# Two residual norms at a block boundary: token sums of output and residual, one pass to the next input, two units side by side

## The diff under test

- Both mean squares of a boundary are formed while the output is still coming. With `x' = x + r*g*y`, where `r` is the inverse root of `y`, the sum of `x'*x'` is the sum of `x*x`, plus `2*r` times the sum of `g*y*x`, plus `r*r` times the sum of `g*g*y*y`. ScalarE squares each output tile out of PSUM; matmuls with the tile as weights and two columns (1 and `g*g`) give the two sums as one column for each 128 tokens. VectorE forms `g*y*x` of each tile and adds them up; two sets of matmuls by a column of twos sum that.
- `root_y` and `root_x` work on columns of 4 numbers for each partition.
- VectorE then makes addition, new `x` and scaled chunk in one pass of three operations for each chunk (`blend`); ScalarE makes the high part (in boundary 1 also the shift), GpSimd all low parts.
- `twin` takes the first two units after a boundary together, by a list of (unit, chunk), and their weights are split by rows. The loop of the up projection on TensorE starts at its second round; in the other engines it starts at the first.
- The end has only `root_y`; `finish` shares the additions between VectorE and GpSimd.

```diff
+TWIN_ORDER = ((0, 0), (1, 0), (0, 1), (0, 2), (1, 1), (0, 3), (0, 4), (1, 2), (0, 5), (0, 6), (1, 3), (0, 7),
+              (1, 4), (1, 5), (1, 6), (1, 7))
...
-        def residual(n, nxt, between=()):
-            out = [("warm", WARM), ("norm", n), ("warm", WARM), ("resid", n), *between] + [("squares", nxt, k) for k in range(KD)]
-            return out + [("warm", WARM), ("norm", nxt), ("warm", WARM), ("apply", nxt)]
...
+        def stage(n):
...
+            for d in range(d0, d1):
+                k, ends, last = 2 * ((d - d0) // per), (d - d0) % per == per - 1, d == d1 - 1
+                out += [("seg", d, 0)] + late
+                late = []
+                if ends:
+                    out += [("square", n, k), ("evac_y", n, k)]
+                if last:
+                    nk = unit_source(d)[1]
+                    out += [("seg", d, 1, 0, nk - 2), ("sums", n, k), ("seg", d, 1, nk - 2, nk), ("square", n, k + 1)]
+                    return out
+                out += [("seg", d, 1)]
+                if ends:
+                    out += [("square", n, k + 1), ("evac_y", n, k + 1)]
+                    late = [("sums", n, k), ("sums", n, k + 1)]
+                if d + 2 < D_END:
+                    out += [("split", d + 2)]
...
+        def boundary(n, nxt):
+
+            v = STAGE[n][1] - 1
+            return [("cross_sums", n, 0), ("sums", n, KD - 1), ("cross_sums", n, 1), ("split", v + 2, 0),
+                    ("root_y", n), ("warm", 4, v + 1), ("spread_y", n), ("root_x", n), ("warm", 2, v + 1), ("spread_x", n),
+                    ("evac_y", n, KD - 1), ("split", v + 2, 1), ("warm", 8, v + 1), ("blend", n, nxt)]
...
 # GpSimd
+            def blend(n, nxt):
                 for k in range(KD):
+                    pool.wait_ge(h_hi, KD * SPLITS[nxt] + k + 1)
+                    pool.tensor_tensor(hL[:, k, :], dl[:, k % 4, :], hH[:, k, :].bitcast(F32), ALU.subtract
+                                       ).then_inc(h_lo[k % 2], 1)
...
 # ScalarE
+            def root_y(n):
+                b = RESID[n] + 1
+                sc.wait_ge(ss_added, KD * (SQUARED[n] + 1))
+                sc.activation(std_y_t, ps[:, 5, 0:4 * TT].rearrange("p (t i) -> p t i", i=4)[:, :, 0], ACT.Sqrt,
+                              bias=eps, scale=1.0 / D).then_inc(std_y, 1)
+                sc.wait_ge(ry_ready, b)
+                for t in range(TT):
+                    ins = sc.activation(nt[:, 0, t * P:(t + 1) * P], ident, ACT.Identity, scale=ry_t[:, t:t + 1])
+                ins.then_inc(diag_y, 1)
...
 # VectorE
+            def square(n, k):
...
+                ve.wait_ge(sq_ready, KD * SQUARED[n] + k + 1)
+                t = cross_acc[:] if k == 0 else prod[:, k % 2, :]
+                ve.scalar_tensor_tensor(out=t, in0=psum_of(n, k), scalar=post_gains[n][:, k:k + 1], in1=xT[:, k, :],
+                                        op0=ALU.mult, op1=ALU.mult).then_inc(crossed, 1)
...
+            def blend(n, nxt):
+
+                b = RESID[n]
+                ve.wait_ge(ry_spread, b + 1)
+                for k in range(KD + 2):
+                    if k < KD:
...
+                        ve.scalar_tensor_tensor(out=ps[:, 5 + 2 * (k % 2), :], in0=outputs[n][:, k, :], scalar=post_gains[n][:, k:k + 1],
+                                                in1=ps[:, 4, :], op0=ALU.mult, op1=ALU.mult).then_inc(mix_ready, 1)
+                    i = k - 1
+                    if 0 <= i < KD:
+                        ve.wait_ge(mix_ready, KD * b + i + 1)
+                        ve.tensor_tensor(xT[:, i, :], xT[:, i, :], ps[:, 5 + 2 * (i % 2), :], ALU.add).then_inc(x_added[0], 1)
+                    i = k - 2
+                    if 0 <= i < KD:
+                        ve.wait_ge(x_added[0], KD * b + i + 1)
+                        if i == 0:
+                            ve.wait_ge(rx_spread, b + 1)
+                        if i >= 4:
+                            wait_h(ve, nxt, i - 4)
+                        ve.scalar_tensor_tensor(out=dl[:, i % 4, :], in0=xT[:, i, :], scalar=gains[nxt][:, i:i + 1],
+                                                in1=ps[:, 6, :], op0=ALU.mult, op1=ALU.mult).then_inc(scaled, 1)
...
 # TensorE
+            def sums(n, k):
...
+                for t in range(TT):
+                    out, cols = (ps[:, 5, 4 * t:4 * t + 1], ones[:, 0:1]) if n == N_POSTF2 else (ps[:, 5, 4 * t:4 * t + 2], sum_cols[n][:, k, :])
+                    mm = pe.matmul(out, sq[:, k % 2, t * P:(t + 1) * P], cols, start=(k == 0 and t == 0), stop=(k == KD - 1 and t == TT - 1))
+                mm.then_inc(ss_added, 1)
...
+            def twin(d0):
...
+                for w, k in TWIN_ORDER:
+                    d = d0 + w
...
+                    if w == 0:
+                        wait_h(pe, nxt, k)
+                    for m in range(2):
+                        cols = slice(m * P, (m + 1) * P)
+                        mm = product(ps[:, 2 * w + m, :], (WH[:, w, k, cols], WL[:, w, k, cols]),
+                                     (hH[:, k, :], hL[:, k, :]), k == 0, k == KD - 1)
...
             def up(f):
...
-                with pe.Fori(0, FF_PAIRS) as j:
+                twin(d0)
+                with pe.Fori(1, FF_PAIRS) as j:
```

More of the change, by code:

```diff
@@ L284, in build @@
         spread_lo = [sem("spread_lo_dve"), sem("spread_lo_act"), sem("spread_lo_pool")]
+        crossed = sem("crossed")
+        cross_added = sem("cross_added")
+        cross_summed = sem("cross_summed")
+        weights_ready = sem("weights_ready")
+        std_y = sem("std_y")
+        ry_ready = sem("ry_ready")
+        diag_y = sem("diag_y")
+        ry_spread = sem("ry_spread")
+        mix_ready = sem("mix_ready")
+        ssx_ready = sem("ssx_ready")
+        std_x = sem("std_x")
+        rx_ready = sem("rx_ready")
+        diag_x = sem("diag_x")
+        rx_spread = sem("rx_spread")
         delta_ready = sem("delta_ready")
-        x_added = [sem("x_added_pool"), sem("x_added_dve")]
+        x_added = [sem("x_added_dve"), sem("x_added_pool")]
         rope_done = sem("rope_done")
@@ L442, in with_squares @@
                     out += [("bias_rows",)]
-            return out + late
-        def residual(n, nxt, between=()):
-            out = [("warm", WARM), ("norm", n), ("warm", WARM), ("resid", n), *between] + [("squares", nxt, k) for k in range(KD)]
-            return out + [("warm", WARM), ("norm", nxt), ("warm", WARM), ("apply", nxt)]
-        steps += with_squares(D_OUT, D_UP1, 1, N_POST1) + residual(N_POST1, N_PREF1) + [("up", 0)]
-        steps += with_squares(D_DOWN1, D_IN2, 4, N_POSTF1) + residual(N_POSTF1, N_PRE2)
+        def boundary(n, nxt):
[3 more added lines that the diff above has]
+                    ("evac_y", n, KD - 1), ("split", v + 2, 1), ("warm", 8, v + 1), ("blend", n, nxt)]
+        steps += stage(N_POST1) + boundary(N_POST1, N_PREF1) + [("up", 0)]
+        steps += stage(N_POSTF1) + boundary(N_POSTF1, N_PRE2)
         for d in range(D_IN2, D_BR0):
-            steps += [("seg", d, 0), ("seg", d, 1), ("evac_in2", d), ("split", d + 2)]
+            steps += [("twin", d)] if d == D_IN2 else [("seg", d, 0), ("seg", d, 1)] if d > D_IN2 + 1 else []
+            steps += [("evac_in2", d), ("split", d + 2)]
             if d == D_IN2 + 6:
@@ L504, in build @@
                 steps += [("merge", step[1] - D_BR2 - 1), ("merge", step[1] - D_BR2)]
-        steps += with_squares(D_OUT2, D_UP2, 1, N_POST2) + residual(N_POST2, N_PREF2) + [("up", 1)]
-        steps += with_squares(D_DOWN2, D_END, 4, N_POSTF2) + [("norm", N_POSTF2), ("resid", N_POSTF2)]
+        steps += stage(N_POST2) + boundary(N_POST2, N_PREF2) + [("up", 1)]
+        steps += stage(N_POSTF2) + [("sums", N_POSTF2, KD - 1), ("root_y", N_POSTF2), ("warm", 4, D_END), ("spread_y", N_POSTF2),
+                                    ("evac_y", N_POSTF2, KD - 1), ("finish",)]
         def by_residue(t):
@@ L532, in walk, with psum_of @@
                     f(*step[1:])
[L534 to L542, removed]
+        outputs = {N_POST1: y1, N_POSTF1: yff, N_POST2: y2, N_POSTF2: yff}
+        post_gains = {N_POST1: colA[:, 1, :], N_POSTF1: colA[:, 3, :], N_POST2: v("g_post_mix_2", 0, 8),
+                      N_POSTF2: v("g_post_ffn_2", 0, 8)}
+        sum_cols = {N_POST1: small[:, 0:16].rearrange("p (k i) -> p k i", i=2),
+                    N_POSTF1: small[:, 24:40].rearrange("p (k i) -> p k i", i=2),
+                    N_POST2: small[:, 0:16].rearrange("p (k i) -> p k i", i=2)}
+        two, eps = small[:, 57:58], small[:, 58:59]
+        std_x_t, rx_t, std_y_t, ry_t, ssx = (small[:, c:c + 4] for c in (40, 44, 48, 52, 60))
+        def psum_of(n, k):
+            d, m = output_tile(n, k)
+            return ps[:, 2 * pair_of(d) + m, :]
         def banks(d):
@@ L623, in _, with cut @@
         def _(pool):
-            def cut(d):
+            def cut(d, part=None):
                 nk = split_chunks(d)
+                if d in BY_ROWS:
```

(144 more changed lines are left out.)

111 lines of the change are left out of this document (57 added, 54 removed).

## The computation

```python
def rms_norm(x, g):
    y = x * lax.rsqrt(jnp.mean(x * x, axis=-1, keepdims=True) + 1e-6)
    return y * g

# first block (512 tokens, 1024 features)
x = x + gt_m * rms_norm(y, g_post_mix)            # y = mixing(...) @ w_out
h = rms_norm(x, g_pre_ffn) * (1.0 + sc_f) + sh_f  # boundary 1
y = conv_ffn(h, w_up, conv_w, conv_b, w_down)
x = x + gt_f * rms_norm(y, g_post_ffn)
# second block
h = rms_norm(x, g_pre_mix_2)                      # boundary 2
...
x = x + rms_norm(merged @ w_out_2, g_post_mix_2)
h = rms_norm(x, g_pre_ffn_2)                      # boundary 3
...
x = x + rms_norm(f @ w_down_2, g_post_ffn_2)      # the end of the kernel
```

## Where the time went without the edit

| | us |
|---|---|
| median of 3 runs | 1746.24 (1745.93 to 1752.27) |
| the profiled execution, own time | 1747.59 |
| its span | 1745.8 |
| TensorE busy | 1598.2 (92%) |
| GpSimd, ScalarE, VectorE busy | 725.5, 670.8, 609.9 |
| granted TensorE clock, 1320 to 1350 us (boundary 3) | 0.89 |
| the same, 1350 to 1400 us (products after it) | 1.00 |
| ScalarE begins to read the kernel's last product | 1722.89 |

### Profiler output for the unedited kernel

The page is one execution under the profiler, slowest core; times in us unless marked ns, Lnnn a source line. Parts: engine busy times, 40 slices in busy tenths (PEclk is TensorE's granted clock), DMA queues, the critical chain, the costliest instruction groups (busy, mean ns, idle before and its releaser), DMA issues.

```text
span 1745.8 us, 19842 instructions
## 1 busy us (share of the span) xinstructions
PE 1598.2 (92%) x7636; PEld 1261.4 (72%) x7636; DVE 609.9 (35%) x939; ACT 670.8 (38%) x996; POOL 725.5 (42%) x616
## 2 busy tenths in 40 slices
PE   7899648699999999899988898999998999999995
PEld 4699535478888888678865567787776888887874
DVE  3664372433333200324024331242305455554002
ACT  2532441354444322332233444453323555554231
POOL 0465101344444544444421136344534455555452
PEclk8999877899999999999998999999999999999998
DMA  8553202412222223212411123222321222222321
GB/s 354 190 222 144 73 1 48 113 48 96 96 96 96 84 85 94 100 39 83 145 48 37 37 78 116 73 73 84 108 74 49 69 85 90 94 96 84 97 85 48
DMA packets 27145, 162.78 MB, mean 93 GB/s; under 512 B 3240, under 2 KB 3368, under 8 KB 12360
## 3 DMA queue, kind: packets, MB, share of 16 engines
q1 hardware_dynamic: 23616, 151.01, 25.2%
q10 hardware_dynamic: 3464, 10.88, 2.4%
HBM read 157.15 MB, written 4.72 MB: 93 GB/s over the span
## 4 chain that ended last, share of the span: by engine, by line
PE 67%; DVE 9%; issue 9%; POOL 8%; ACT 3%; DMA 3%; POOLq 0%; SPq 0%; DVEq 0%; ACTq 0%
PE ps L1445 58%; POOL WL L664 6%; PE ps L1426 2%; DMA adaw<-w_ada_dram 2%; PE ps L1648 1%; DMA raw<-w_up_dram 1%; PE ps L1662 1%; DVE dl L1131 1%; PE ps L1675 1%; DVE nt L1107 1%; DVE xT L1137 1%; PE ps L1433 1%; DVE S L1367 1%; ACT S L829 1%; POOL WL L630 1%
## 5 line engine op out<-in xcount | busy, mean ns | idle before, releaser
L630 POOL TENSOR_TENSOR WL<-raw,WH 128x512 fp32r<-128x512 f32 (+2 forms) x368 | 399.1, 1113 | 671.7 <-ACT WH L739 671.6
L1445 PE MATMUL ps<-hH,WH 128*128 128x512 f32 x1136 | 458.1, 403 | 10.8 <-DVE hL L1123 5.6
L1445 PE MATMUL ps<-hL,WH 128*128 128x512 f32 x1136 | 451.3, 397 | 0.0
L1445 PE MATMUL ps<-hH,WL 128*128 128x512 f32 x1136 | 451.2, 397 | 0.0
L664 POOL TENSOR_TENSOR WL<-raw,WH 128x512 fp32r<-128x512 f32 x176 | 247.2, 1435 | 247.8 <-ACT WH L861 247.8
L1445 PEld LDWEIGHTS ps<-hH,WH 128*128 128x128 f32 x1136 | 215.0, 189 | 68.7 <-issue 14.7
L739 ACT ACTIVATE WH<-raw 128x1024 fp32r<-128x1024 f32 (+3 forms) x184 | 160.2, 896 | 248.5 <-PE ps L1445 232.0
L1445 PEld LDWEIGHTS ps<-hH,WL 128*128 128x128 f32 x1136 | 214.9, 189 | 52.2
L1445 PEld LDWEIGHTS ps<-hL,WH 128*128 128x128 f32 x1136 | 214.8, 189 | 49.9 <-issue 0.5
L1445 PE MATMUL ps<-hidH,WH 128*128 128x512 f32 x352 | 139.6, 397 | 1.1 <-POOL WL L664 1.1
L1445 PE MATMUL ps<-hidH,WL 128*128 128x512 f32 x352 | 137.1, 390 | 0.0
(11 more groups left out here) (230 smaller groups left out, 2269.0 us busy)
## 6 DMA issues: line engine op xcount, KB each, us to landing
raw<-w_up_dram SPq DMA_DIRECT2D x44, 1024.0 KB, 4.9
raw<-w_in_dram SPq DMA_DIRECT2D x36, 1024.0 KB, 4.9
adaw<-w_ada_dram SPq DMA_DIRECT2D x20, 1024.0 KB, 7.1
raw<-w_down_dram SPq DMA_DIRECT2D x16, 768.0 KB, 4.1
raw<-w_down_dram SPq DMA_DIRECT2D x16, 640.0 KB, 3.9
adap<-w_ada_dram SPq DMA_DIRECT2D x4, 1024.0 KB, 18.3
xT<-x_dram ACTq DMA_DIRECT2D x2, 2048.0 KB, 11.2
raw<-w_mem_kv_dram SPq DMA_DIRECT2D x4, 1024.0 KB, 4.8
```

The source lines that it names most:

```text
L630: pool.tensor_tensor(WL[:, d % 2, ks, cols], raw[:, d % 2, ks, cols], WH[:, d % 2, ks, cols].bitcast(F32), ALU.subtract).then_inc(lo_done, 1)
L1445: mm = pe.matmul(out, lhs[x], rhs[y], start=(first and i == 0), stop=(last and i == 2))
```

## On the chip

Faster: a run takes 2.5% less time than it did.

| kernel | median us | ratio to before, 95% interval |
|---|---|---|
| before | 1748.43 (1745.93 to 1752.27) | 1 |
| after | 1704.72 (1704.39 to 1706.16) | 0.9754 (0.9737 to 0.977) |

What follows compares the result with a forecast made beforehand. The prediction took TensorE to bound the kernel, with the change acting where it has no products. Terms: 1746 - 60 (boundaries) - 6 (end) + 9 (late first unit) + 5 (lower clock) = 1694 us, range 1678 to 1712.

Steps and rivals of the forecast that it cites:

- About 20 us at each of three boundaries: Last product to first product at a boundary: 12 to 13 us instead of 32, about 20 less, 60 in all.
- The same 20 us at boundary 1: Boundary 1, starting from a late weight load at 311.6, products from 348.95: also about 20 us less.
- The end, about 6 us: Last product to end of span, 22.9 us: loses the wide diagonal and part of the additions, about 6 us.
- A first unit that ends late, 4.5 us in each block: Up projection: the pair's first unit ends late, next unit ready some 4.5 us too late, 9 for both blocks.
- A lower clock after the gaps, 5 us: After the gaps: a lower granted clock may take 5 us more.
- The late split carried through all rounds (the way to a slower kernel): Up loops: late split persists through 20 remaining rounds, 4.5 us each, 90 against 66 won, about 1770 us; slower 0.03.

## Looking back

### Why the prediction was right, and which terms were off

The main cause of the outcome: the second root of a boundary is known before the new residual exists, and so one pass can make the first chunk at once. With the eight additions put ahead of the scaling again, and nothing else changed, the kernel took 1729.6 us instead of 1704.7. With the second root computed from the new residual as well, it took 1752.6, as slow as before the change (1748.4); that run overstates the price, as its second round was dearer than the old one, 21.9 us against 17.1 in boundary 3. The shorter way to the first root, 6.3 of boundary 3's 19.9 us, is read from the traces; no run put the wide first root back.

- **About 20 us at each of three boundaries.** The prediction left out the second round and the pass of additions, and gave the rest 12 to 13 us. Boundaries 2 and 3 gave 19.4 and 19.9 us, and 12.4 and 12.9 us are left. The parts fit too. In boundary 3 it is 6.2 us to the end of the first spread, where 5 were forecast before hand-overs; VectorE's six operations take the forecast 4.1; high and low part take 2.2 instead of 2.
- **The same 20 us at boundary 1.** It gave 14.5: this term was mis-sized by 5.5 us. The prediction took the path to start at the late weights. But TensorE stood ahead of its last two chunks in a token sum, whose square ScalarE made only after copying those weights, and it ended its unit 6.6 us after they had come, at half clock. With the sum put behind the unit, weights to first product took 20.2 us instead of 22.8, at the same low clock. With the sum left in front, but the granted clock back at 0.99 while the sums ran (the run with one unit after the other, which differs from the kernel after only behind this path), the same path took 20.2 us too. So order and clock are each worth 2.6 us. No run had both, and none put that square ahead of the copy.
- **The end, about 6 us.** It gave 6.7: 23.3 to 16.6 us from the last product. No run tried it by itself.
- **A first unit that ends late, 4.5 us in each block.** The mechanism is as told, at a smaller size: TensorE stands 3.6 us at the second round of the up projection, in both blocks, until the low parts of the next unit are there. With the first unit's chunks taken one after the other, the wait is gone and the kernel 8.8 us faster. That order lets TensorE wait for chunks, but the stretch from first product to second round is 25.0 us with it and 27.8 with the pair side by side, so in the up projections the pairing costs more than it saves. At boundary 2, where no such wait follows, the pair takes 22.5 us side by side and 25.0 one after the other. No run mixed the two orders.
- **A lower clock after the gaps, 5 us.** Two of the three pairs have about 1.5 us of it, matmuls 0.43 us apart instead of 0.23 for 3 us. Each second round has up to 1.4 more behind the standstill, so some 5.8 us in all. The size was right; half of it comes from the standstill, not from the boundary. With a longer group of warming matmuls (matmuls whose result nobody reads) ahead of the pair, its slow stretch went, and the kernel took 1707.2 us, no less: the group held up the first product.
- **Left out of the sum.** The products of the down projection took 126.0 us instead of 125.0; by the trace the token sums between them take 5.9 us for seven tiles, where the old sums took 3.9 for six, and the products themselves 1.0 less. Much the same goes for the second down projection and for the stretch ahead of boundary 3, about 3 us over the kernel. And 1.1 came from weights that landed later at boundary 1, where they vary by 3 us between the runs.
- **From 1694 to 1704.7 us.** The three boundaries gave 6.2 us less than 60, and the terms left out are 4.1. The sum started from 1746, while the profiled run of the kernel before took 1747.6. Against that the end gave 0.7 more, and wait and low clock together took 0.8 less than 14. Most misses point the same way, and the time lies in the range of 1678 to 1712 us all the same; the largest miss, boundary 1, is a wait that the prediction did not see.
- **The late split carried through all rounds (the way to a slower kernel).** It did not happen: the wait stands at the second round alone, and from the next round on the up loop has none.

### What to carry to other kernels

A norm of a sum x + r*y needs no pass over the sum: the sums over x, x*y and y*y are to be had while y is still coming, and then both roots are small columns and the first output chunk needs only its own operands. What the early root is worth is only cashed in if the passes behind it are merged: here 24.9 of 43.7 us went with the merged pass. And before two units are interleaved to hide a slow feed, look at what the first unit's end releases: its buffer, and with it the next unit's load and split. The same interleaving saved 2.5 us at one boundary and cost 2.8, and a slow stretch behind it, at the two others.

### What the runs showed of the hardware

- **VectorE beside GpSimd.** Before, VectorE's four products with the identity took four times as long while GpSimd was splitting weights. Timeline of boundary 3 before, GpSimd and then VectorE:

```profile
1322.54 4.93 POOL L630 TENSOR_TENSOR WL<-raw,WH 128x512 fp32r<-128x512 f32 x4 [10.65 <-ACT WH L739]
...
1324.32 3.43 DVE L1107 TENSOR_SCALAR nt<-ident_t,nt 128x128 f32<-128x128 f32 x4
...
1344.87 0.87 DVE L1107 TENSOR_SCALAR nt<-ident_t,nt 128x128 f32<-128x128 f32 x4
```

  3.43 us beside GpSimd, 0.87 without. The change makes this diagonal on ScalarE, in 1.28 us beside the same split. It also adds to the residual an operand that lies in PSUM, the memory into which TensorE writes: 0.68 us for an addition, also while GpSimd makes low parts, where the old one, with both operands in SBUF and GpSimd at work, took 1.78. The Trainium skill, page "SBUF — State Buffer", section "Who interferes with whom", has it that a VectorE instruction with two SBUF inputs, or a `tensor_scalar` in a two-port mode, contends with GpSimd, while one with at most one SBUF input outside those modes does not; the rows agree.
- **Half clock reaches further than the gap.** Matmuls of 512 columns start 0.43 us apart in the slow stretches, at a granted clock of 0.50, and 0.23 elsewhere, at 1.00: the two levels of TensorE's clock (1.2 and 2.4 GHz). The Trainium skill, page "TensorE: Matmul & The Clock Gate", Part 1, gives 426.7 and 215.7 ns for these; the slow one agrees, the fast one is a little longer here. The same eight instructions of a token sum take 0.95 us at the high level (boundary 3) and 1.87 at the low one (boundary 1). When the second round was put back with such sums, they ran at 0.50 and took 13.8 us for eight chunks, which is one reason why it came out dearer than its old form.
- **Slow loads behind a store of another queue.** ScalarE begins to copy the weights of boundary 1 24.1 to 25.2 us after its store of the bias rows is issued (288.49 to 312.69 in the kernel after), in every run. Their load is issued some 2.6 us after the store and takes 21.4 to 22.5 us, and the next three take 13.0 to 22.2, while loads of this size take 4.9 us as a rule. That the store holds them up is not shown, as no run took it away. The Trainium skill, page "DMA: Bandwidth & Descriptors", section "Issuing engines are not separate DMA queues", says that transfers of different issuing engines run on the same 16 DMA engines and interleave, which fits.
